# A hybrid decoder layer on eight cores: two column tiles as one group, and seven more prefetch slots in dead columns of h

## The chip, the cores and the metric

The kernel runs on all 8 cores of one Trainium2 chip. Each core computes 64 of the 512 tokens with a full copy of the weights; the cores don't talk to each other. The metric is the device time of the slowest core, in us, as the median of several runs. Engines are named TensorE (PE), VectorE (DVE), ScalarE (ACT) and SyncE (SP), which issues nearly all loads.

## The reference

One decoder layer in float32, D = 2048, 512 tokens:

```
h = RMSNorm(x); p = h @ W_in
y = concat[ SSD(z, xbc, dt), DSA(q, k, v, q_idx, k_idx, w_idx), ShortConv(b, c, h) ] @ W_out;  x = x + y
x = x + ( silu(conv3(h2 @ W_gate)) * (h2 @ W_up) ) @ W_down,   h2 = RMSNorm(x), d_ff = 5632
```

SSD is Mamba-2's scan: 16 heads of 64, 2 groups, state 128, a causal convolution of width 4 with SiLU over x, B and C, a D skip, a SiLU(z) gate and a grouped RMSNorm. DSA scores the keys with a small indexer, keeps 128 per query and attends with 8 heads. Shapes and types of the change are those of the reference; nothing of the computation is changed.

## The kernel before

**Numbers.** Each float32 matrix is split in a high part (rounded to the type that TensorE multiplies fast) and the low rest, and a product is three matmuls: high·high, high·low, low·high. So every weight goes through three engines.

**Units.** All weights are cut in 394 units of 128 partitions × 1024 float32 (4 KB per partition, 512 KB). SP loads a unit into a slot (line 420), ACT writes the high part (`high(n)`, line 753), DVE the low part by subtraction (`low(n)`, line 1049, "the split" below), PE multiplies (`unit(n)`, lines 445 to 468) and counts it in `w_used`. Four high/low buffers lie between DVE and PE (`NW = 4`), so the split of unit n waits until unit n − 4 has been used. ACT and DVE run three units ahead of PE (`AHEAD = 3`), and after their part of unit n + 3 they do the other work that is written down for step n in `side(n)`; PE does its `side(n)` right behind unit n. Each engine's order is thus fixed by hand: what waits in a side step holds all later units of that engine.

**Slots.** A slot is free once DVE's split of its unit is done. `BEFORE[n]` names the unit whose slot unit n takes. 7 slots (`raw`) serve from the start, 9 more come with unit 59, when attention is finished, 3 with unit 93 (SSD's buffers of x and state) and one with unit 104. SP issues in order of n. So unit n is issued after the split of unit n − 7, later n − 16, n − 19, and from 110 on n − 20.

**Order of the groups.** misc and b (units 0 to 5), qi, q and k (to 29), v (30 to 37), xs0 to xs3 (38 to 45), xs4 to xs7 mixed with c and z0 (46 to 65; xs6 is units 56 and 59, xs7 61 and 64), z1 (66 to 73), sch, scc, scb (74 to 97), four groups out of 8 units (98 to 129), eleven pairs of gate and up, 8 units each (130 to 305), four groups down of 22 (306 to 393). An xs unit covers 128 columns and 8 k-tiles with all 512 tokens; most others cover 512 columns and 2 k-tiles with the core's own 66 tokens. So h (`hhi`, `hlo`, 16 k-tiles × 512 tokens each) is needed whole until xs7, and after it only in its last 72 columns.

**SSD.** For each xs tile t the lists XPAD, XSILU, XTR, XDD and XSTATE give the steps in which DVE scales it by rstd and convolves it (`taps`, `last_taps`), ACT applies SiLU, PE transposes it, DVE multiplies it by dt and by the decay weights, and PE adds it to the state. The steps of PE that follow use it: 74 (C·B and C·state), 75 (segment sums), 81 (the diagonal part). SSD's and the feed-forward part's buffers lie over h and over `work`, once those are dead.

Of the kernel before, what the change touches and what calls it, by code (L numbers as in the profile page):

```python
# [170 lines left out]
def hybrid_block(nc, xT, x_own_d, w_all, params, relb, cmats, onehot, cmask_d, valid_d, bias_rows, out):  # L171
# [5 lines left out]
    with ExitStack() as ctx:  # L177
# [24 lines left out]
        with ExitStack() as r:  # L202
            late = r.enter_context(nc.sbuf_tensor("late", [P, 2, KT, T], F32))

        with ExitStack() as r:
            h2hi = r.enter_context(nc.sbuf_tensor("h2hi", [P, KT, OWN], F32R))
            h2lo = r.enter_context(nc.sbuf_tensor("h2lo", [P, KT, OWN], F32R))
            h2pair = r.enter_context(nc.sbuf_tensor("h2pair", [P, KT, 2, OUT], F32R))
            apair = r.enter_context(nc.sbuf_tensor("apair", [P, FT, 2, OUT], F32R))
            fold_r = r.enter_context(nc.sbuf_tensor("fold_r", [P, OUT], F32))  # L210
            down_sb = r.enter_context(nc.sbuf_tensor("down_sb", [P, COLS], F32))
            x2 = r.enter_context(nc.sbuf_tensor("x2", [P, D], F32))
            h2 = r.enter_context(nc.sbuf_tensor("h2", [P, 2, 4, OWN], F32))
            x2sq = r.enter_context(nc.sbuf_tensor("x2sq", [P, COLS], F32))
            gtok = r.enter_context(nc.sbuf_tensor("gtok", [P, 2, COLS], F32))
            utok = r.enter_context(nc.sbuf_tensor("utok", [P, 2, COLS], F32))
            gconv = r.enter_context(nc.sbuf_tensor("gconv", [P, 4, OUT], F32))
            gtap = r.enter_context(nc.sbuf_tensor("gtap", [P, 4, OUT], F32))
            gsilu = r.enter_context(nc.sbuf_tensor("gsilu", [P, 4, OUT], F32))

            r.enter_context(nc.sbuf_tensor("after", [P, 112 + 3344], F32))
            act = r.enter_context(nc.sbuf_tensor("act", [P, 2, 4, OUT], F32))
            res = r.enter_context(nc.sbuf_tensor("res", [P, 2, COLS], F32))
# [47 lines left out]
        hs = late[:, 0, 0:8, 0:P].rearrange("p (g j) n -> p g j n", g=2)  # L271
        seg_l, gmat = late[0:OWN, 0, :, P:P + OWN], late[0:OWN, 0, :, P + OWN:P + 2 * OWN]
        ybuf, ysq = (late[0:OWN, 1, 0:8, c:c + P] for c in (0, 2 * P))
        zs = [wk(R2 + MORE * U, 512, OWN).rearrange("p (t n) -> p t n", t=4), late[0:OWN, 1, 4:8, P:2 * P]]
# [1223 lines left out]
```

## Time and profile before

| what | value |
|---|---|
| median of 3 runs | 828.58 us (828.15 to 828.59) |
| the profiled execution's own time | 829.9 us |
| its span, slowest core (core 1) | 828.1 us |
| span of the other cores | 823.8 to 827.9 us |
| mean granted clock of TensorE | 0.978 to 0.987 of full speed |
| busy: PE, PEld, DVE, ACT | 739.6, 476.2, 641.9, 518.5 us |
| moved by DMA | 215.04 MB in 59994 packets |

Busy times are sums over the instructions of an engine. A busy PE is not PE at its peak, since matmuls overlap. The own time of an execution is some 2 us more than the span from its first to its last instruction. Times inside the execution count from the span's start.

### The profile page before, as it was taken

The numbers are of one execution on the slowest core, as the hardware profiler recorded it, in microseconds if no ns is written. First come the engines' busy times: TensorE is split into PE (matmuls) and PEld (weight loads), VectorE is DVE, ScalarE is ACT, GpSimd is POOL, SyncE is SP. The second block draws the span as 40 slices with busy tenths as digits, with TensorE's granted clock in tenths as the row PEclk, the third lists the DMA queues.
The fourth block names the chain that finished last, engine by engine and source line by source line (L and its number), as shares of the span: only waits on it lengthen the run. The fifth ranks groups of instructions, "written<-read, shape, count | busy, mean of one in ns | idle before, by whom it ended". The sixth has DMA issues, their size and how long they took to land.

```text
span 828.1 us, 9457 instructions; the slowest of 8 cores (823.8 to 828.1 us)
## 1 busy us (share of the span) xinstructions
PE 739.6 (89%) x3277; PEld 476.2 (58%) x3277; DVE 641.9 (78%) x769; ACT 518.5 (63%) x621; POOL 0.2 (0%) x4
## 2 busy tenths in 40 slices
PE   4899999999999999999989999988889887877775
PEld 2677668877788776655555555554455444433332
DVE  4857466965656658998889999988898888878775
ACT  5645454333544436787887777776666776767664
POOL 0000000000000000000000000000000000000000
PEclk9999999999999999999999999999999998999999
DMA  9866553232126956999999999999999999999994
GB/s 264 291 153 203 163 170 100 90 127 90 59 69 203 312 172 224 314 320 332 332 327 328 334 325 340 322 337 314 337 322 330 330 325 337 322 329 334 325 322 159
DMA packets 59994, 215.04 MB, mean 260 GB/s; under 512 B 6958, under 2 KB 7086, under 8 KB 59880
## 3 DMA queue, kind: packets, MB, share of 16 engines
q1 hardware_dynamic: 57968, 210.92, 78.1%
q10 hardware_dynamic: 1978, 3.51, 1.9%
q8 instruction: 26, 0.43, 0.2%
q14 instruction: 22, 0.18, 0.1%
HBM read 213.14 MB, written 1.13 MB: 259 GB/s over the span
## 4 chain that ended last, share of the span: by engine, by line
PE 46%; DMA 33%; DVE 10%; issue 4%; ACT 4%; SPq 2%; DVEq 0%; ACTq 0%
DMA work<-w_all 24%; PE ps L445 13%; PE ps L447 12%; PE ps L446 12%; DMA raw<-w_all 7%; DVE wlo L1049 6%; ACT whi L753 2%; DMA work<-xT 2%; SPq L420 2%; PE ps L533 2%; PE ps L466 1%; PE ps L468 1%; PE ps L621 1%; PE ps L640 1%; PE ps L585 0%
## 5 line engine op out<-in xcount | busy, mean ns | idle before, releaser
L1049 DVE TENSOR_TENSOR wlo<-raw,whi 128x1024 fp32r<-128x1024 f32 x178 | 214.0, 1222 | 104.4 <-ACT whi L753 102.1
L1049 DVE TENSOR_TENSOR wlo<-work,whi 128x1024 fp32r<-128x1024 f32 x216 | 257.4, 1221 | 40.6 <-ACT whi L753 38.5
L753 ACT ACTIVATE whi<-raw 128x1024 fp32r<-128x1024 f32 x178 | 185.9, 1056 | 157.0 <-PE ps L447 130.3
L753 ACT ACTIVATE whi<-work 128x1024 fp32r<-128x1024 f32 x216 | 224.1, 1056 | 70.1 <-DMA work<-w_all 40.9
L466 PE MATMUL ps<-wlo,apair 128*64 128x512 f32 x176 | 74.9, 429 | 34.6 <-DVE wlo L1049 33.5
L445 PE MATMUL ps<-whi,hhi 128*128 128x512 f32 (+3 forms) x256 | 101.7, 397 | 0.4 <-DVE wlo L1049 0.4
L447 PE MATMUL ps<-whi,hlo 128*128 128x512 f32 (+3 forms) x256 | 99.3, 388 | 0.0
L446 PE MATMUL ps<-wlo,hhi 128*128 128x512 f32 (+3 forms) x256 | 98.7, 386 | 0.0
L445 PE MATMUL ps<-whi,h2hi 128*66 128x512 f32 x176 | 72.3, 411 | 24.5 <-DVE wlo L1049 23.6
L445 PE MATMUL ps<-hhi,whi 128*128 128x512 f32 x176 | 72.5, 412 | 14.4 <-DVE wlo L1049 12.8
L466 PE MATMUL ps<-wlo,h2pair 128*64 128x512 f32 x176 | 72.0, 419 | 2.8 <-DVE wlo L1049 2.5
L446 PE MATMUL ps<-hlo,whi 128*128 128x512 f32 x176 | 70.7, 402 | 0.0
L447 PE MATMUL ps<-whi,h2lo 128*66 128x512 f32 x176 | 70.7, 401 | 0.0
L446 PE MATMUL ps<-wlo,h2hi 128*66 128x512 f32 x176 | 70.6, 401 | 0.0
L447 PE MATMUL ps<-hhi,wlo 128*128 128x512 f32 x176 | 70.6, 401 | 0.0
L468 PE MATMUL ps<-whi,apair 128*128 128x512 f32 x172 | 69.2, 402 | 0.0
L468 PE MATMUL ps<-whi,h2pair 128*128 128x512 f32 x165 | 66.0, 400 | 0.0
L466 PEld LDWEIGHTS ps<-wlo,apair 128*64 128x64 f32 x176 | 24.2, 137 | 72.1 <-DVE wlo L1049 67.2
L445 PEld LDWEIGHTS ps<-whi,h2hi 128*66 128x66 f32 x176 | 24.4, 139 | 49.7 <-DVE wlo L1049 36.4
L445 PEld LDWEIGHTS ps<-whi,hhi 128*128 128x128 f32 (+3 forms) x256 | 42.1, 164 | 18.1 <-issue 3.5
L447 PEld LDWEIGHTS ps<-whi,hlo 128*128 128x128 f32 (+3 forms) x256 | 41.9, 164 | 15.9
L446 PEld LDWEIGHTS ps<-wlo,hhi 128*128 128x128 f32 (+3 forms) x256 | 42.1, 164 | 14.0 <-issue 0.3
(221 smaller groups left out, 805.0 us busy)
## 6 DMA issues: line engine op xcount, KB each, us to landing
work<-w_all SPq DMA_DIRECT2D x216, 512.0 KB, 18.7
raw<-w_all SPq DMA_DIRECT2D x178, 512.0 KB, 16.6
work<-xT SPq DMA_DIRECT2D x8, 512.0 KB, 15.3
work<-bias_rows ACTq DMA_DIRECT2D x16, 66.0 KB
bias_rows<-work ACTq DMA_DIRECT2D x1, 595.0 KB
x<-x_own ACTq DMA_DIRECT2D x1, 528.0 KB
cm<-cmats ACTq DMA_DIRECT2D x1, 384.0 KB
out<-res ACTq DMA_DIRECT2D x3, 128.0 KB, 7.1
```

The lines of the kernel that those rows point to most:

```text
L420: sy.dma_start(raw_slot(n), w_all[n]).then_inc(raw_loaded[SLOT[n]], 16)
L445: M(dst, a_hi_, b_hi, start=first, stop=False)
L446: M(dst, a_hi_, b_lo, start=False, stop=False)
L447: return M(dst, a_lo_, b_hi, start=False, stop=last)
L466: ins = M(bank(b, OUT), pair[:, k, 0, :], wlo[:, s, w], start=False, stop=False)
L468: ins = M(bank(b), both, whi[:, s, w], start=False, stop=k == last_k)
L533: return nc.tensor.transpose(dst, src, C("ident", rows))
L621: M(bank(4, OWN), qT[rows, h // 2, :], kT[rows, h // 2, :], start=True, stop=True).then_inc(att_s, 1)
L640: ins = M(bank(6 + t // 4, c0=(t % 4) * P, n=P), btok[:, t // 4, c, :], xdd[:, t % 2, c, :], start=c == 0, stop=c == NCH - 1)
L753: A(whi[:, n % NW, :], raw_slot(n), ACT.Copy).then_inc(hi_ready, 1)
L1049: V.tensor_tensor(wlo[:, n % NW, :], raw_slot(n), whi[:, n % NW, :].bitcast(F32), ALU.subtract).then_inc(lo_ready, 1)
```

## The change

- xs6 and xs7 become one group, `xy`: its four units (57, 59, 62, 64) cover both tiles' 256 columns and 4 k-tiles each. After unit i of xy the k-tiles 4i to 4i + 3 of h are needed only in their last columns.
- Seven slots are added in the first 256 columns of h, four k-tiles of `hhi` or `hlo` each (`SIDE`: unit, then the xy unit that it waits for and the quarter of rows). They come with units 77, 78, 81, 82, 86, 87 and 90. A load into such a slot writes 4 pieces of 1 KB per partition in place of one of 4 KB. Unit n is then issued after the split of n − 23 (91 to 100), n − 26 (104 to 113) and n − 27.
- The feed-forward part's `apair` grows over the same columns; six of the seven slots are given up one by one, at the start of gate 1, 3, 5, 7, 9 and down 0. Of 27 slots 21 remain. In all 50 loads go into the seven slots, 43 of them units of number 100 or more.
- The three late slots come with units 101 to 103 and the last one with 114.
- xs6's and xs7's steps move behind unit 64 (the X lists); xs7 has an accumulator of its own. SSD's further steps move by 1 to 3 units.
- The four groups out begin with two units each, then follow the rest of each.
- SSD's and the feed-forward's buffers lie in the last 256 columns of h and in `work`, some in broken views. `x_own` is loaded as 66 × 16 rows of 512 B instead of 66 of 8 KB. Twelve semaphores of q and k become six.

```diff
-    g += [("xs", j, 2) for j in range(8)] + [("c", 0, 4), ("z", 0, 8), ("z", 1, 8)]
+    g += [("xs", j, 2) for j in range(6)] + [("xy", 0, 4), ("c", 0, 4), ("z", 0, 8), ("z", 1, 8)]
...
-                [("xs", j, i) for j in range(4, 8) for i in range(2)], [0, 2, 1, 2, 1, 2, 1, 2])
-UNITS += [(_kind, _j, _i) for _kind, _j, _n in GROUPS[HEAD + 4 + 8 + 2:] for _i in range(_n)]
+                [("xs", j, i) for j in (4, 5) for i in range(2)] + [("xy", 0, i) for i in range(4)], [0, 2, 1, 2, 2, 1, 2, 1])
+UNITS += [(_kind, _j, _i) for _kind, _j, _n in GROUPS[HEAD + 4 + 7 + 2:HEAD + 4 + 7 + 6] for _i in range(_n)]
+UNITS += [("out", j, i) for j in range(NOUT) for i in range(2)]
+UNITS += [("out", j, i) for j in range(NOUT) for i in range(2, KT // 2)]
+UNITS += [(_kind, _j, _i) for _kind, _j, _n in GROUPS[HEAD + 4 + 7 + 6 + NOUT:] for _i in range(_n)]
...
+    elif _kind == "xy":
+        _b = [1, 0]
...
-LATE = 4
-NSLOT = NRAW + MORE + LATE
-N_MORE, N_LATE, N_LAST = 59, 93, 104
 AHEAD = 3
+
+N_MORE, N_STATE, N_DIAG = 59, 101, 114
+SIDE = {77: (0, 0), 78: (0, 4), 81: (1, 1), 82: (1, 5), 86: (2, 2), 87: (2, 6), 90: (3, 3)}
+NSIDE = NRAW + MORE + len(SIDE)
+NSLOT = NSIDE + 4
+_fresh = list(range(NRAW)) + list(range(N_MORE, N_MORE + MORE)) + list(SIDE) + [N_STATE, N_STATE + 1, N_STATE + 2, N_DIAG]
+_until = [NU] * NSLOT
+for _s, (_u, _q) in enumerate(SIDE.values()):
+    if _q < 5:
+        _until[NRAW + MORE + _s] = FIRST["gate", 2 * _q + 1]
+    elif _q == 5:
+        _until[NRAW + MORE + _s] = FIRST["down", 0]
...
+        while _until[SLOT[_held[0]]] <= _n:
+            _held.pop(0)
...
-XPAD = [40, 42, 44, 46, 50, 55, 60, 65]
-XSILU = [41, 43, 45, 47, 51, 56, 61, 68]
-XTR = [41, 43, 45, 48, 52, 57, 62, 69]
-XDD = [42, 44, 46, 49, 53, 58, 63, 70]
-XSTATE = [42, 44, 46, 50, 54, 59, 64, 72]
+XPAD = [40, 42, 44, 46, 50, 55, 65, 67]
+XSILU = [41, 43, 45, 47, 51, 56, 68, 70]
+XTR = [41, 43, 45, 48, 52, 57, 69, 71]
+XDD = [42, 44, 46, 49, 53, 58, 70, 72]
+XSTATE = [42, 44, 46, 50, 54, 59, 71, 74]
...
+        H2 = 256
+        hs = late[:, 0:8, H2:H2 + P].rearrange("p (g j) n -> p g j n", g=2)
+        gmat, seg_l = late[0:OWN, KT:2 * KT, H2:H2 + OWN], late[0:OWN, KT:2 * KT, H2 + OWN:H2 + 2 * OWN]
+        ybuf = late[0:OWN, 8:16, H2:H2 + P]
+        zs = [wk(R2 + MORE * U, 512, OWN).rearrange("p (t n) -> p t n", t=4), late[0:OWN, 4:8, H2:H2 + P]]
+        cbm = small[0:OWN, 1008:1008 + 2 * OWN].rearrange("p (g t) -> p g t", g=2)
+        cacc7 = late[:, 28:30, 0:H2]
...
+        h2hi, h2lo = (late_r[:, 0:KT, c:c + OWN] for c in (H2, H2 + OWN))
+        h2 = late[:, 0:8, H2 + 2 * OWN:H2 + 3 * OWN].rearrange("p (s j) t -> p s j t", s=2)
+        gconv, gtap = (late[:, r:r + 4, H2 + 2 * OWN:H2 + 2 * OWN + OUT] for r in (8, 12))
+        h2pair = late_r[:, KT:2 * KT, H2:H2 + 2 * OUT]
+        x2 = late[0:OWN, KT:2 * KT, H2 + P:T]
+        apair = late_r[:, 0:FT // 2, 0:H2]
+        utok = late[:, 28:32, 0:H2].rearrange("p (s r) n -> p s r n", s=2)
...
+            if i < NSIDE:
+                r = 4 * list(SIDE.values())[i - NRAW - MORE][1]
+                return late[:, r:r + 4, 0:H2]
+            return wk(R2 - U if i == NSLOT - 1 else (i - NSIDE) * U, U)
+        def like_slot(x, n):
+            return x.rearrange("p (r c) -> p r c", r=4) if NRAW + MORE <= SLOT[n] < NSIDE else x
...
-                if n == N_LATE:
+                if n in SIDE:
+                    sy.wait_ge(w_used, INDEX["xy", 0, SIDE[n][0]] + 1)
+                if n == N_STATE:
 
                     sy.wait_ge(state_acc, 8)
                     sy.wait_ge(xdd_ready, 8)
-                if n == N_LAST:
+                if n == N_DIAG:
 
                     sy.wait_ge(ydiag_ready, 1)
                     sy.wait_ge(skip_added, 1)
                 if BEFORE[n] >= 0:
 
                     sy.wait_ge(lo_ready, BEFORE[n] + 1)
-                sy.dma_start(raw_slot(n), w_all[n]).then_inc(raw_loaded[SLOT[n]], 16)
+                sy.dma_start(raw_slot(n), like_slot(w_all[n], n)).then_inc(raw_loaded[SLOT[n]], 16)
...
+                if kind == "xy":
+                    for c in range(2):
+                        b = BANKS[kind, j][c]
+                        if i == 0:
+                            pe.wait_ge(bank_read[b], ORDINAL[kind, j][c])
+                        for kk in range(4):
+                            k, w = 4 * i + kk, slice((2 * kk + c) * P, (2 * kk + c + 1) * P)
+                            ins = three(bank(b), whi[:, s, w], wlo[:, s, w], hhi[:, k, :], hlo[:, k, :], k == 0, k == KT - 1)
                     ins.then_inc(w_used, 1)
...
-                if n == 74:
+                if n == 76:
...
-                if n == 75:
+                if n == 77:
...
-                A(whi[:, n % NW, :], raw_slot(n), ACT.Copy).then_inc(hi_ready, 1)
+                A(like_slot(whi[:, n % NW, :], n), raw_slot(n), ACT.Copy).then_inc(hi_ready, 1)
...
-                if n in (69, 73):
-                    g = (n - 69) // 4
+                if n in (70, 75):
+                    g = (n - 70) // 5
                     sc.wait_ge(state_acc, 4 * g + 4)
-                    wait_group(sc, "xs", 7)
+                    wait_group(sc, "xy", 0)
...
-                if n in (66, 75):
-                    g = (n - 66) // 9
+                if n in (66, 77):
+                    g = (n - 66) // 11
+                    if g:
+                        sc.wait_ge(yoff_ready, 1)
...
-                    sc.dma_start(x2[0:OWN, :], x_own_d).then_inc(xo_loaded, 16)
+                    sc.dma_start(x2, x_own_d.rearrange("t (j n) -> t j n", n=P)).then_inc(xo_loaded, 16)
...
-                V.tensor_tensor(wlo[:, n % NW, :], raw_slot(n), whi[:, n % NW, :].bitcast(F32), ALU.subtract).then_inc(lo_ready, 1)
+                V.tensor_tensor(like_slot(wlo[:, n % NW, :], n), raw_slot(n), like_slot(whi[:, n % NW, :].bitcast(F32), n), ALU.subtract).then_inc(lo_ready, 1)
...
-                    wait_group(ve, "xs", t)
-                    b = BANKS["xs", t][0]
+                    key, c = (("xs", t), 0) if t < 6 else (("xy", 0), t - 6)
+                    wait_group(ve, *key)
+                    b = BANKS[key][c]
                     ve.wait_ge(conv_done, t + 2)
                     V.tensor_tensor(cpad[:, 3:], bank(b), rstd[:, :], ALU.mult).then_inc(bank_read[b], 1)
-                    wait_read(ve, "xs", t)
-                    ve.wait_ge(conv_silu, t + 2)
-                    taps(cpad, 3, T, cacc, t, conv_done, t < 7)
+                    wait_read(ve, *key, c)
+                    ve.wait_ge(conv_silu, min(t, 6) + 2)
+                    if t < 7:
+                        taps(cpad, 3, T, cacc, t, conv_done, t < 6)
+                    else:
+                        taps(cpad, 3, T, cacc7, 7, conv_done, False, halves)
+                if n == XPAD[6] + 1:
+                    last_taps(cpad, 3, T, cacc, 6, conv_done)
                 if n == XPAD[7] + 1:
-                    last_taps(cpad, 3, T, cacc, 7, conv_done)
+                    last_taps(cpad, 3, T, cacc7, 7, conv_done, halves)
```

## Rows read from the trace of the kernel before

**Rows 1.** Page: DMA rows, 40 slices of 20.7 us: busy tenths, GB/s.

```profile
DMA  9866553232126956999999999999999999999994
GB/s 264 291 153 203 163 170 100 90 127 90 59 69 203 312 172 224 314 320 332 332 327 328 334 325 340 322 337 314 337 322 330 330 325 337 322 329 334 325 322 159
```

**Rows 2.** The chain that ended last, from 500 to 828 us, by line.

```profile
by line: DMA work<-w_all 60.1%; DMA raw<-w_all 17.9%; DVE wlo L1049 5.4%; SPq L420 4.7%; ACT whi L753 3.6%; issue 1.4%; PE ps L466 1.4%; PE ps L468 1.0%; PE ps L737 0.3%; ACT down_sb L993 0.3%; DVE gtap L1324 0.3%; DVE gconv L1325 0.3%; DVE
```

**Rows 3.** DMA queue of the weights, 0–290, 0–340, 500–800 us: packets, MB, share.

```profile
q1 hardware_dynamic: 12282, 44.74, 48.8%
...
q1 hardware_dynamic: 15245, 55.54, 51.3%
...
q1 hardware_dynamic: 26968, 98.21, 99.5%
```

**Rows 4.** Weight issues, us to landing: 0–290, 290–340, 130–180 us; 600–790 us.

```profile
raw<-w_all SPq DMA_DIRECT2D x66, 512.0 KB, 5.0
work<-w_all SPq DMA_DIRECT2D x12, 512.0 KB, 7.2
...
work<-w_all SPq DMA_DIRECT2D x17, 512.0 KB, 6.7
raw<-w_all SPq DMA_DIRECT2D x7, 512.0 KB, 5.0
...
raw<-w_all SPq DMA_DIRECT2D x9, 512.0 KB, 3.3
...
DMA to landing us min/median/max: 17.5/19.4/21.5
```

**Rows 5.** Timeline: DVE's copy of an up group (two in succession).

```profile
464.07 0.68 DVE L1317 COPY utok<-ps 128x512 f32<-128x512 f32 x1
...
486.89 0.68 DVE L1317 COPY utok<-ps 128x512 f32<-128x512 f32 x1
```

**Rows 6.** Splits on DVE (line 1049) started by 290, 310, 340 us: busy (count).

```profile
0.00:290.00 290.00, 75.47 (x63) 0.99 0.54 164
0.00:310.00 310.00, 82.57 (x69) 0.99 0.54 165
0.00:340.00 340.00, 101.19 (x84) 0.99 0.55 172
```

**Rows 7.** Timeline of ACT: splits of units 61 and 68, with idle time before.

```profile
285.01 1.04 ACT L753 ACTIVATE whi<-work 128x1024 fp32r<-128x1024 f32 x1
308.86 1.06 ACT L753 ACTIVATE whi<-raw 128x1024 fp32r<-128x1024 f32 x1 [2.88 <-PE ps L447]
```

**Rows 8.** Stretches (busy PE, PEld, DVE, ACT), and DVE's timeline: xs7's convolution and products.

```profile
290.00:300.00 10.00, 10.00 (x49) 7.87 (x48) 6.63 (x8) 2.92 (x4) 0.00 (x0) 1.00 0.44 144
310.00:330.00 20.00, 19.67 (x107) 12.00 (x106) 17.92 (x19) 14.01 (x18) 0.00 (x0) 1.00 0.65 212
...
311.09 0.68 DVE L1188 TENSOR_TENSOR work<-ps,rstd 128x512 f32<-128x512 f32 x1
311.81 0.49 DVE L1059 TENSOR_SCALAR work<-work,pc 128x512 f32<-128x512 f32 x1
312.33 0.75 DVE L1060 SCALAR_TENSOR_TENSOR work<-work,pc 128x512 f32<-128x512 f32 x1
...
320.25 0.28 DVE L1164 TENSOR_TENSOR work<-ps,small 66x128 f32<-66x128 f32 x1
320.45 0.68 DVE L1166 TENSOR_TENSOR work<-ps,small 128x512 f32<-128x512 f32 x1
```

**Rows 9.** DMA queues and issue, 1–10 us (parameters), 98–105 us (bias tiles).

```profile
q10 hardware_dynamic: 144, 0.15, 5.2%
...
pc<-params ACTq DMA_DIRECT2D x1, 147.5 KB, 4.6
...
q1 hardware_dynamic: 268, 0.97, 45.1%
q10 hardware_dynamic: 326, 0.51, 26.0%
```

More of the change, by code:

```diff
@@ L202, in hybrid_block @@
         with ExitStack() as r:
-            late = r.enter_context(nc.sbuf_tensor("late", [P, 2, KT, T], F32))
+            late = r.enter_context(nc.sbuf_tensor("late", [P, 2 * KT, T], F32))
         with ExitStack() as r:
[L206 to L223, printed above, removed]
+            late_r = r.enter_context(nc.sbuf_tensor("late_r", [P, 2 * KT, T], F32R))
         def C(name, n=P):
@@ L269, in hybrid_block @@
         ntmp, qsq = wk(R2 + 4400, T), wk(R2 + 3336, 512, OWN)
[L271 to L274, printed above, removed]
-        cbm = late[0:OWN, 1, 8:10, 0:OWN]
-        ynorm = late[:, 0, 8:16, 0:OWN].rearrange("p (g j) t -> p g j t", g=2)
@@ new lines, in hybrid_block @@
+        cbm = small[0:OWN, 1008:1008 + 2 * OWN].rearrange("p (g t) -> p g t", g=2)
+        cacc7 = late[:, 28:30, 0:H2]
+        x2sq, ysq = (late[0:OWN, r:r + 2, 0:H2].rearrange("p r (a n) -> p r a n", n=P) for r in (28, 30))
+        ynorm = late[:, 16:24, H2:H2 + OWN].rearrange("p (g j) t -> p g j t", g=2)
+        schs, scbt, prod = late[0:SCW, 0:4, H2:H2 + P], late[0:OWN, 0:4, H2:H2 + P], late[0:SCW, 4:8, H2:H2 + P]
+        scu, sct = late[:, 24:28, H2:H2 + OWN], late[:, 28:32, H2:H2 + OWN]
@@ L282, in sm @@
+        down_sb = wk(3076, COLS)
+        gtok, res = (wk(3588, 2 * COLS).rearrange("p (s n) -> p s n", s=2) for _ in range(2))
+        gsilu = wk(4612, 4 * OUT).rearrange("p (j t) -> p j t", j=4)
+        fold_r = wk(4868, OUT)
         def sm(at, n, rows=P):
@@ L461, in pair_unit @@
                     w = slice(kk * COLS, (kk + 1) * COLS)
-                    both = pair[:, k, :, :].rearrange("p s t -> p (s t)")
+                    both = h2pair[:, k, :] if kind == "up" else apair[:, k // 2, (k % 2) * P:(k % 2 + 1) * P]
                     if k == 0:
                         M(bank(b), both, whi[:, s, w], start=True, stop=False)
-                    ins = M(bank(b, OUT), pair[:, k, 0, :], wlo[:, s, w], start=False, stop=False)
+                    ins = M(bank(b, OUT), both[:, 0:OUT], wlo[:, s, w], start=False, stop=False)
                     if k:
@@ L719, in side @@
                     for p in range(4):
-                        ins = M(bank(5, c0=p * OUT, n=OUT), utok[:, g % 2, p * P:(p + 1) * P], fold_r[:, :], start=True, stop=True)
+                        ins = M(bank(5, c0=p * OUT, n=OUT), utok[:, g % 2, p // 2, (p % 2) * P:(p % 2 + 1) * P], fold_r[:, :], start=True, stop=True)
                     ins.then_inc(gu_tr, 1)
@@ L809, in side @@
                 if n == 29:
-                    sc.wait_ge(q_ss, 1)
-                    rsqrt(qrs, qss, 1.0 / HD, q_r0)
+                    sc.wait_ge(qk_ss, 1)
+                    rsqrt(qrs, qss, 1.0 / HD, qk_r0)
                 if n == 32:
-                    sc.wait_ge(q_tr, 1)
-                    A(qT.rearrange("p j t -> p (j t)"), bank(4, n=4 * OWN), ACT.Copy, scale=par("gq")).then_inc(q_copied, 1)
+                    sc.wait_ge(qk_tr, 1)
+                    A(qT.rearrange("p j t -> p (j t)"), bank(4, n=4 * OWN), ACT.Copy, scale=par("gq")).then_inc(qk_copied, 1)
                 if n == 29:
@@ L881, in side @@
                         sc.wait_ge(b_own, t + 1)
-                    A(convT[:, t % 2, :], cacc, ACT.Silu, bias=par("cb", t)).then_inc(conv_silu, 1)
+                    if t < 7:
+                        A(convT[:, t % 2, :], cacc, ACT.Silu, bias=par("cb", t)).then_inc(conv_silu, 1)
+                    else:
+                        A(halves(convT[:, 1, :]), cacc7, ACT.Silu, bias=par("cb", 7)).then_inc(conv_silu, 1)
                 if n == 57:
@@ L1443, in lay_out @@
             w_all[u] = split(w[:, OFF_C:OFF_C + 2 * P], 4)
+        elif kind == "xy":
+            w_all[u] = split(w[:, OFF_XS + 6 * P:OFF_XS + 8 * P], 4)
         elif kind in at:
```

154 lines of the change are left out of this document (80 added, 74 removed).

## The prediction, made before the changed kernel was run

> **What bounds the kernel now.** I read the page first. Its slices of DMA and GB/s [rows 1] split the execution in three: up to about 270 us the DMA engines are mostly idle, from about 270 to 340 us they are busy on and off, and from 340 us to the end they are at 9 in every slice with about 330 GB/s. All of the weight stream goes over one queue: 98.21 MB in the 300 us from 500 to 800 us [rows 3], which is 0.327 MB per us, or 1.60 us for a unit of 0.524 MB. The chain from 500 us on [rows 2] is 78% weight DMAs. A unit lands 19.4 us after its issue in that stretch [rows 4], so some 12 units are in flight: the slots are not what is short there, the rate of the DMA engines is.
>
> Before that the computation is slower than the stream. A pair of a gate and an up group (16 units) takes 486.89 − 464.07 = 22.8 us [rows 5], or 1.43 us per unit, so the engines gain 0.17 us per unit on the stream and overtake it near 510 us, where the chain turns to DMA. What counts is therefore how many units have landed when the stream becomes continuous. Everything after that is a fixed number of bytes at a fixed rate.
>
> By 290 us the queue had moved 44.74 MB, by 340 us 55.54 MB [rows 3]. In units, less the 8 of x: 77.3 and 97.9. Fifty us of full rate would have been 31.2 units; 20.6 came. The missing 10.6 units are 17 us of idle DMA. They are idle for want of slots: by 290 us 78 units had been issued and 24 more by 340 us [rows 4], while the subtraction that frees a slot had started 63 and 84 times [rows 6]. The head of issue is always 16 units in front of it, from unit 93 on 19 and 20.
>
> **The change part by part.**
>
> *Seven slots.* Loads 77, 78, 81, 82, 86, 87 and 90 go into new memory. The first pair waits for unit 57 (the first of xy). The counter of used units reaches 58 when the split of unit 61 may start, at 285.0 us [rows 7]; before, unit 76 was issued at 285.9 us. Units 81 and 82 wait for unit 59, 86 and 87 for 62, and 90 for 64, which was finished by 308.9 us [rows 7]. Unit 91 then needs unit 68's split instead of 75's. So by 311 us the head of issue is 91 instead of 84. In the 24 us from 285 us 15 units are to be moved, 1.6 us each, which the stream can just do. That is up to 7 units × 1.60 = 11.2 us, of 17 us idle. SP is in order: behind each gate all later loads wait. But each gate opens with the unit whose split would have let the load of the next old slot go anyway, within a unit.
>
> *xs6 and xs7 as one group.* The same 96 matmuls and the same 4 loads, in another order. Both tiles are complete only after unit 64, so xs6's convolution moves from side step 60 to 65 and 66. It is one product with rstd, one scaling and three multiply-adds: 0.68 + 0.49 + 3 × 0.75 = 3.4 us of DVE, and 0.28 + 0.68 = 1.0 us for its two products with dt and the weights [rows 8]. From 290 to 300 us, where this work lies now, the DVE was busy for 6.6 of 10 us; from 310 to 330 us for 17.9 of 20 us [rows 8]. So 4.4 us of work go where 2.1 us of idle time lie. There are also new waits: z1's first unit (66) uses bank 1, which is now read only by that product, behind unit 68's split: 1.05 + 1.22 + 0.68 us after unit 64, less the 1.4 us of unit 65, so PE stands some 1.6 us with the z1 and sch units queued behind it, and the state of xs6 at step 71 waits for a DVE step queued behind the split of unit 73. The wait of z1's activation for yoff lies on ACT ahead of the split of unit 81 and ends with PE's step 76. I take all together at 4.5 us later for every split from unit 77 on; the bounds are 2.3 us (all idle time used) and 8 us (idle time and both waits not overlapped). By itself this costs nothing at the end, since computation has the time until 510 us. Its price is that slots come free later while the stream still needs them.
>
> *What the two give together at 340 us.* Before, 84 splits had started by 340 us, at about 1.6 us each; 4.5 us late they are 81. From unit 104 on the lead is 26 (27 from 115), so some 106 units are issued, against 102. The units in flight were 102 − 97.9 = 4.1; the queue keeps the engines busy with about 2 (a landing in an almost empty queue takes 3.3 us [rows 4]). So 104.2 have landed, 6.3 more than before: 6.3 × 1.60 = 10.1 us. With the splits 8 us late, head and landings are 2 units less: 6.9 us.
>
> *Rows of 1 KB.* The seven slots lie in 4 rows of 256 columns: each partition's 4 KB arrive as 4 pieces. Going through the slot table, 50 loads use them and 43 of these come at unit 100 or later, where the stream is continuous. The trace has no 1 KB piece. Nearest is the parameter load (147.5 KB in 128 rows, 1.18 KB each): 5.2% of 16 engines × 9 us = 7.5 us for 0.15 MB, 50 us per MB [rows 9]. The weight queue in 500 to 800 us: 99.5% of 4800 us for 98.21 MB, 48.6 us per MB [rows 3]. By bytes that is 3%, 0.05 us a load and 2 us in all. By pieces (58 ns each, 4 for 4 KB against 199 ns) it is 17%, 0.28 us and 12 us. The bias tiles (2 KB rows) cost 26% of 112 us for 0.51 MB, 57 us per MB, beside 52 in the weight queue of the same window [rows 9]; 10% for halving would be 30% for quartering, 0.48 us and 21 us. Below, it is nothing, if what the engines wait for is memory. I stay near the row that is nearest in size, 0.065 us a load, 2.8 us.
>
> The Trainium skill (DMA: Bandwidth & Descriptors, "Why small descriptors are slow") puts about 3 cycles on every packet beside one cycle per 32 bytes. As an estimate from that page, 4 × 35 against 131 cycles, 7% or 4.7 us in place of 2.8, and 821.6 + 1.9 = 823.5 for the time. It speaks against the change, and the parameter row (3% more per MB) agrees in direction but with less.
>
> *x_own* goes as 66 × 16 pieces of 512 B instead of 66 rows of 8 KB: at 58 ns a piece 61 us on 16 engines, 3.8 us, against 1.6 us for 0.54 MB at 48.6 us per MB, so 0 to 2.2 us; taken 0.3 us, as the pieces are half as long as the priced ones.
>
> *At nothing:* the later gates of units 101 and 114 (the lead of 23 and 26 opens them with splits 78 and 88, past the state and diagonal steps at 74 and 84; if one were late, SP would hold all loads for that time, 0.6 units per us). The retiring of slots from unit 146 (27 down to 21, above the 20 of before and the 12 in flight). The new order of out (the first quarter of each of the four groups needs only attention's y, so SSD's y is due 6 units later; without this the 4.5 us would meet unit 100). Broken views on DVE and ACT: a product with three-level operands takes 0.68 us, like the plain one [rows 8]. The merged semaphores: same waits in the same order.
>
> **Sum.** −10.1 + 2.8 + 0.3 = −7.0 us against this execution's own 829.9 us (span 828.1), 822.9; the median of the runs stands 1.3 lower, so 821.6.
>
> **Rivals.**
> *A, the memory bounds, small pieces are free:* the slots' whole gain, 828.6 − 10.1 = 818.5. For it: the parameter row is hardly dearer per MB. The Trainium skill (HBM Reference, head table) has two cores share one memory domain; by that rule pieces only fill waiting time. No row here separates memory from engines. 0.18.
> *B, the pieces cost by number (the other side):* 12.1 + 2.2 against 10.1, so 828.6 + 4.2 = 832.8. It decides from 0.23 us a load. For it: the 2 KB rows. Against: the parameter row. 0.12, including the dearer end near 839.
> *C, the SSD stretch starves the stream:* DVE and PE waits of 8 us and more after unit 65, 6.9 − 3.1 gives 824.8, and 12 us (4.7 units less than forecast) would leave no gain, 829.1. For it: DVE is already 90% busy there. Against: idle time of 2.1 us remains to be used, and nothing but the xs6 work is added. 0.15.
> *D, the change does not do what it says:* a gate on xy opens late and SP holds everything; no gain, 828 to 829. Against: the times of [rows 7]. 0.05.
> *Forecast:* 819.5 to 824.5, 0.50.
>
> The range: from A's 818 less 1 us for the rate, 817, to between C and B, 829.5. A difference of 0.2% (1.7 us, under 826.9 or over 830.2) is about what this measurement can tell from no change. Faster: A, forecast, most of C, 0.80. Same: D, the tail of C and B's cheap edge, 0.10. Slower: 0.10.
>
> **What would show it.** At 310 us 91 issued instead of 84, and at 340 us some 55.54 + 3.3 MB moved by the weight queue. DMA slices at 9 from about 285 us on, save single gaps before 345 us. The chain turns to DMA some 65 units later than now, near unit 280. The rate from 500 to 800 us: 98.21 MB less about 1% by my price, less 4% by B's. The splits from unit 78 on 4.5 us later. Wrong would be: gaps in the slices after 345 us (C), or the same bytes at 340 us as before (D), or a rate below 0.320 MB per us (B).

## The result and the profile after

The changed kernel takes 832.21 us (median of 5 runs, four of them from 830.35 to 833.19), the kernel before 828.58 us (827.66 to 829.55). Some executions of either kernel fall into a slower state, in which the cores of one die run at a lower clock (here one of the five, 869.55 us): medians include them, and the ratios and intervals leave them out, so that a ratio can differ by 0.1% from the quotient of the two medians beside it. The ratio is 1.0043 with a 95% interval of 1.0027 to 1.0058: slower by 3.6 us, where 7.0 us less were forecast. The profiled execution took 830.35 us; its slowest core (core 7) has a span of 828.6 us. That is only 0.5 us more than the span of before, so what follows from these two traces has to add up to about nothing and not to 3.6 us.

The slices of the changed kernel, as in [rows 1]:

```profile
DMA  8975561332227996999999999999999999999993
GB/s 253 311 174 187 167 196 55 115 114 81 74 76 241 315 301 210 295 306 312 314 330 311 318 312 333 311 331 324 318 333 315 334 313 337 320 335 325 325 316 140
```

The slices are counted from 1. The DMA engines are now full from slice 14 (270 us) on, with one gap at slice 16 (310 to 331 us). But in the twelve slices from 331 to 580 us they carry 295, 306, 312, 314, ... GB/s where before it was 314, 320, 332, 332, ...: as busy as before, with fewer bytes.

Issues by 310 us and the weight queue's packets, MB and share in 0–310, 0–340, 340–500 and 500–800 us, in the changed kernel:

```profile
raw<-w_all SPq DMA_DIRECT2D x67, 512.0 KB, 4.9
work<-w_all SPq DMA_DIRECT2D x18, 512.0 KB, 7.5
late<-w_all SPq DMA_DIRECT2D x7, 512.0 KB, 6.8
...
q1 hardware_dynamic: 16962, 52.06, 52.4%
...
q1 hardware_dynamic: 19514, 59.06, 54.3%
...
q1 hardware_dynamic: 22596, 49.57, 98.5%
...
q1 hardware_dynamic: 33188, 97.07, 99.5%
```

The same queue in the kernel before, 340–500 us:

```profile
q1 hardware_dynamic: 14202, 51.71, 98.4%
```

So 92 loads (67 + 18 + 7) were issued by 310 us, and at 340 us 59.06 MB had moved against 55.54 [rows 3]: 3.52 MB, 6.7 units or 10.7 us ahead. From there the lead melts: 49.57 against 51.71 MB in 340 to 500 us (4.1 units, 6.5 us), 97.07 against 98.21 [rows 3] in 500 to 800 us (2.2 units, 3.5 us). At 800 us 0.24 MB of it are left, 0.7 us. The share of busy time did not change in either stretch. What changed is the engine time of a megabyte: 98.5% of 16 × 160 us for 49.57 MB is 50.9 us, before 48.7 us.

The chain of the changed kernel from 500 to 828 us, as in [rows 2]:

```profile
by line: DMA work<-w_all 28.2%; DMA raw<-w_all 15.1%; DMA late<-w_all 12.6%; DVE wlo L1095 8.3%; PE ps L496 6.9%; PE ps L498 5.1%; PE ps L475 3.3%; issue 3.0%; ACT whi L793 2.9%; PE ps L476 2.8%; PE ps L477 2.8%; SPq L450 2.3%; PE ps L761 0
```

DMA is 56% of it instead of 78%: the computation holds the lead longer, and then the stream, slower than before, decides all the same. Followed back from the end, the chain's first long piece of DMA starts at 594.6 us.

Splits started by 310, 340 and 400 us, as in [rows 6], and the stretch 310 to 330 us (busy PE, PEld, DVE, ACT), as in [rows 8]:

```profile
0.00:310.00 310.00, 84.90 (x70) 1.00 0.57 177
0.00:340.00 340.00, 99.32 (x82) 0.99 0.58 182
0.00:400.00 400.00, 144.69 (x121) 0.99 0.65 201
...
310.00:330.00 20.00, 16.44 (x73) 10.97 (x72) 16.03 (x20) 11.20 (x17) 0.00 (x0) 0.83 0.66 210
```

Before, PE was busy for 19.67 of these 20 us and DVE for 17.92. DVE was not filled up by the added work, as the forecast had it. Both engines stand, waiting for each other, and PE's granted clock is 0.83 of full speed where it was 1.00. The waits of the changed kernel from 300 to 345 us (total, times, longest):

```profile
DVE wlo L1095 <- ACT whi L793: 13.7, 7, 4.4
ACT whi L793 <- PE ps L477: 11.7, 10, 4.5
...
PE ps L680 <- DVE work L1212: 2.9, 1, 2.9
...
PE ps L475 <- DVE work L1235: 1.8, 1, 1.8
```

Line 680 is the state of an xs tile, waiting 2.9 us for its product with dt; line 475 waits 1.8 us for bank 1. The kernel before has neither wait: its PE never stands longer than 0.3 us there. Two PE waits hold units 66 and 72, and with them ACT and DVE three units ahead. What follows the second is seen in windows of 2 us, from 316 to 328 us (PE, PEld, DVE, ACT, POOL, clock):

```profile
316.00:318.00 2.00, 1.40 (x6) 0.54 (x5) 1.97 (x3) 0.72 (x1) 0.00 (x0) 1.00 0.63 182
318.00:320.00 2.00, 0.00 (x0) 0.00 (x0) 2.00 (x4) 0.00 (x0) 0.00 (x0) 0.85 0.52 152
320.00:322.00 2.00, 1.68 (x8) 1.68 (x9) 0.27 (x1) 1.64 (x4) 0.00 (x0) 0.50 0.68 240
...
326.00:328.00 2.00, 2.00 (x10) 1.15 (x9) 0.79 (x1) 1.51 (x3) 0.00 (x0) 0.94 0.75 260
```

PE stands for 2.9 us, and its clock is at 0.50 (1.2 of 2.4 GHz) until 326 us. All eight cores show it: their mean clock over 310 to 330 us is 0.91 on seven and 0.83 on this one, so 1.8 and 3.4 us of full speed are gone. In the kernel before it is 1.00 on every core.

### The profile page after: what moved, and what is told of

It is laid out like the page before. It is cut to its first block, busy times and chain, and to the rows that moved or that the text cites. A ratio compares the mean times of both kernels' runs of the same rounds, so it can differ in the third digit from the quotient of the medians.

```text
span 828.6 us, 9458 instructions; the slowest of 8 cores (825.1 to 828.6 us)
## 1 busy us (share of the span) xinstructions
PE 739.1 (89%) x3277; PEld 475.1 (57%) x3277; DVE 640.1 (77%) x769; ACT 518.0 (63%) x621; POOL 0.2 (0%) x4
## 4 chain that ended last, share of the span: by engine, by line
PE 52%; DMA 24%; DVE 13%; issue 5%; ACT 4%; SPq 1%; DVEq 0%; ACTq 0%
PE ps L475 14%; PE ps L477 13%; PE ps L476 13%; DMA work<-w_all 11%; DVE wlo L1095 8%; DMA raw<-w_all 6%; DMA late<-w_all 5%; PE ps L496 3%; PE ps L498 2%; ACT whi L793 2%; DMA work<-xT 2%; PE ps L573 2%; SPq L450 1%; PE ps L680 1%; PE ps L661 1%
## 5 line engine op out<-in xcount | busy, mean ns | idle before, releaser
L1095 DVE TENSOR_TENSOR wlo<-work,whi 128x1024 fp32r<-128x1024 f32 x187 | 224.2, 1223 | 42.9 <-ACT whi L793 41.5
L793 ACT ACTIVATE whi<-work 128x1024 fp32r<-128x1024 f32 x187 | 194.7, 1056 | 67.3 <-DMA work<-w_all 37.0
L496 PE MATMUL ps<-wlo,late_r 128*64 128x512 f32 x352 | 148.1, 428 | 38.8 <-DVE wlo L1095 37.6
L498 PE MATMUL ps<-whi,late_r 128*128 128x512 f32 x337 | 136.0, 403 | 0.0
L496 PEld LDWEIGHTS ps<-wlo,late_r 128*64 128x64 f32 x352 | 48.6, 138 | 107.4 <-DVE wlo L1095 96.3
L475 PE MATMUL ps<-whi,late_r 128*66 128x512 f32 x176 | 71.6, 407 | 21.1 <-DVE wlo L1095 20.2
L498 PEld LDWEIGHTS ps<-whi,late_r 128*128 128x128 f32 x337 | 65.6, 195 | 20.8 <-issue 3.3
L476 PE MATMUL ps<-wlo,late_r 128*66 128x512 f32 x176 | 70.3, 399 | 0.0
L477 PE MATMUL ps<-whi,late_r 128*66 128x512 f32 x176 | 70.1, 398 | 0.0
L1095 DVE TENSOR_TENSOR wlo<-late,whi 128x1024 fp32r<-128x1024 f32 x50 | 60.7, 1222 | 8.8 <-ACT whi L793 8.5
L793 ACT ACTIVATE whi<-late 128x1024 fp32r<-128x1024 f32 x50 | 52.4, 1055 | 13.9 <-PE ps L477 8.3
```

The lines of the kernel that those rows point to most:

```text
L475: M(dst, a_hi_, b_hi, start=first, stop=False)
L476: M(dst, a_hi_, b_lo, start=False, stop=False)
L477: return M(dst, a_lo_, b_hi, start=False, stop=last)
L496: ins = M(bank(b, OUT), both[:, 0:OUT], wlo[:, s, w], start=False, stop=False)
L498: ins = M(bank(b), both, whi[:, s, w], start=False, stop=k == last_k)
L793: A(like_slot(whi[:, n % NW, :], n), raw_slot(n), ACT.Copy).then_inc(hi_ready, 1)
```

## The experiments

The chips differ by some us (before takes 822 us on those used here), so every ratio is against the kernel before as it was timed together with the experiment. Experiments 1 to 4 were timed together, 5 to 8 together on another chip, 9 to 11 together on that same chip. The side loads meant below are those into the seven new slots. By the slot table, 23 of the 43 late ones are among units 105 to 199, which land from 340 to 500 us, 17 among units 200 to 384, which land from 500 to 800 us.

**1. The kernel before, with the same 43 loads in pieces of 1 KB.** The four quarters are exchanged on both sides, so that they stay separate pieces.

```diff
+                dst, src = raw_slot(n), w_all[n]
+                if n in PIECES:
+                    dst = dst.rearrange("p (r c) -> p r c", r=4)[:, ::-1, :]
+                    src = src.rearrange("p (r c) -> p r c", r=4)
-                sy.dma_start(raw_slot(n), w_all[n]).then_inc(raw_loaded[SLOT[n]], 16)
+                sy.dma_start(dst, src).then_inc(raw_loaded[SLOT[n]], 16)
```

> The kernel before, unchanged but for 43 weight loads (the same unit numbers, 100 and up, that use the side slots in the changed kernel): each writes its 4 KB per partition as 4 pieces of 1 KB, in reversed order, and the weights are laid out to match, so all results are the same. Theory P (a 1 KB piece costs engine time by number: the change lost in 340 to 800 us about 6 of its 6.7 units, 0.25 us for each of 43 loads): +9 to +12 us, 838 to 841, and the weight queue moves under 98 MB in 500 to 800 us. Theory M (memory is what bounds, pieces are free, and the change lost its gain to its later SSD and the fuller queue): within 2 us of before.

832.19 us, ratio 1.0123 (1.0110 to 1.0136), so 10.1 us, or 0.235 us a load. The forecast's 0.065 us is refuted, and with it rival A, in which memory hides the pieces. The time is that of the slowest core; the median over all cores and runs rose from 818.2 to 826.7 us, 0.20 us a load.

**2. The change without the seven slots.** xy, the moved steps, the new order of out and the buffers stay; the late slots come with 94 and 107.

```diff
-N_MORE, N_STATE, N_DIAG = 59, 101, 114
-SIDE = {77: (0, 0), 78: (0, 4), 81: (1, 1), 82: (1, 5), 86: (2, 2), 87: (2, 6), 90: (3, 3)}
+N_MORE, N_STATE, N_DIAG = 59, 94, 107
+SIDE = {}
```

> The changed kernel without its seven side slots (SIDE empty, the three late slots with units 94 to 96, the last with 107): the xy group, the moved steps, the new order of out, the broken buffers and the 512 B rows of x_own remain. Theory P: the later splits cost DMA time between 310 and 340 us, 1 to 4.5 us, so 830 to 833, and no loss of rate after 340 us. Theory M: 4 us or more of loss and a stream that stays slower than before after 340 us though no 1 KB piece is left.

828.09 us, ratio 1.0069 (1.0055 to 1.0082): 5.7 us, more than the range expected. The weight queue's row from 0 to 340 us in this kernel:

```profile
q1 hardware_dynamic: 15097, 55.00, 50.6%
```

And in the kernel before (experiment 5):

```profile
q1 hardware_dynamic: 15534, 56.60, 50.7%
```

It is 1.60 MB behind at 340 us, 3.1 units or 4.9 us. Over all eight cores the median is 1.6 MB behind at 340 us and 1.4 MB at 800 us, so the loss is made before the stream is continuous. The 5.7 us are the price of all that this kernel keeps: beside the group also the short rows of x_own, the new order of out, and three late slots that come one unit later than before.

**3. The seven slots given up from unit 165 on.** 24 side loads are left, 17 of them late.

```diff
+RETIRE = 165
+for _s in range(len(SIDE)):
+    _until[NRAW + MORE + _s] = min(_until[NRAW + MORE + _s], RETIRE)
```

> The changed kernel with all seven side slots given up by unit 165 (20 slots from there): some 24 loads of 1 KB pieces instead of 50 and the same early lead. Theory P: 26 loads fewer at 0.25 us each, 6 us less than the change, 825 to 827, provided that by unit 165 the lead needs no more than 20 slots; if it still does, up to 4 us of the lead are lost again. Theory M: like the change, 832.

825.09 us, ratio 1.0030 (1.0012 to 1.0048), no better than the change (1.0031 in experiment 6). The expectation missed. The spans of four cores of this kernel, and core 7's stretch of 440 to 500 us (busy PE, PEld, DVE, ACT; clock, DMA share, GB/s):

```profile
core 3: 813.1 us, clock 0.994
core 4: 812.9 us, clock 0.990
...
core 6: 821.9 us, clock 0.951
core 7: 822.8 us, clock 0.954
...
440.00:500.00 60.00, 57.67 (x232) 35.13 (x231) 56.71 (x66) 47.76 (x51) 0.00 (x0) 0.84 0.90 292
```

Core 7 of the change itself in the same stretch (experiment 6), at about the same clock:

```profile
440.00:500.00 60.00, 57.68 (x232) 35.25 (x231) 55.69 (x65) 47.99 (x52) 0.00 (x0) 0.83 1.01 321
```

Six cores at full clock end at 812.9 to 815.9 us, where the change's cores at full clock (0.98 and more, experiment 6) end at 819.4 to 822.0: there the expected 6 us are gained. On the two cores whose granted clock was 0.84 of full speed in that stretch, the computation falls behind; with 20 slots the stream then stops for want of a free one (0.90 busy), with more slots it does not. The slowest core counts, and ten of the twelve executions have such a pair; the two without one took 819.8 and 820.1 us. So slots beyond the 12 loads in flight also carried the stream over a stretch of low clock, and the remark "at nothing" on their retiring holds for the change (21 slots, late) but not for earlier.

**4. h in two halves of 256 columns,** so that a quarter of rows of one half is contiguous: the seven slots take 4 KB per partition in one piece. All else as in the change, x_own too.

```diff
-            late = r.enter_context(nc.sbuf_tensor("late", [P, 2 * KT, T], F32))
+            late = r.enter_context(nc.sbuf_tensor("late", [P, 2, 2 * KT, T // 2], F32))
...
-                return late[:, r:r + 4, 0:H2]
+                return late[:, 0, r:r + 4, :].rearrange("p r c -> p (r c)")
```

> The changed kernel with h (and all that lies over it) stored as two halves of 256 columns, each with its 32 rows of k-tiles in succession. The seven side slots are then contiguous, and their loads write 4 KB pieces like all others; TensorE reads the 512 columns of h from two pieces of 256, and ScalarE and VectorE write them so. Theory P: the whole gain of the slots comes through: 818 to 820.5, and 51.7 MB or more in 340 to 500 us. Theory M: like the change, 830 to 832. If reading h in two pieces costs TensorE time, the projections before 300 us are longer by that.

817.89 us, ratio 0.9944 (0.9930 to 0.9958): 4.6 us faster than before. The sign is as expected, the gain about half. Against experiment 2 the seven slots, in one piece, are worth 0.0125, 10.3 us. Against the change (1.0031 in experiment 6, on the other chip) the pieces cost 0.0087, 7.1 us, or 0.17 us for each of 43 loads. Reading h in two pieces costs nothing that shows: the split of unit 57, behind the projections, starts at 268.0 us here and at 268.1 us in experiment 6 (medians of the cores).

**5 and 6. The kernel before and the change again,** on the chip of the experiments, without an edit.

> The kernel before without any edit, for a trace from the chip on which the next three run. Its landings, 97 to 101 units by 340 us, and its splits give the baseline for them; all theories expect the same.

822.76 us.

> The changed kernel without any edit, on the same chip as the other runs of this call. Theory P (pieces cost 0.23 us a load, the group's later splits cost some 5 us, the slots bring some 10 us): 3 to 5 us slower than before, and between 340 and 800 us some 6 units fewer than the kernel before. Theory M would need the same rate as before.

824.5 against 822.65 us, ratio 1.0031 (1.0017 to 1.0045), 2.6 us. The weight queue in 340–500 and 500–800 us, first the change, then the kernel before:

```profile
q1 hardware_dynamic: 23135, 50.68, 98.9%
...
q1 hardware_dynamic: 33465, 98.08, 99.9%
```

```profile
q1 hardware_dynamic: 14403, 52.44, 98.6%
...
q1 hardware_dynamic: 27192, 99.02, 99.8%
```

The deficit is 1.76 and 0.94 MB, 5.4 and 2.9 us: 0.23 us for each of 23 loads and 0.17 us for each of 17. By 340 us the change had moved 58.19 MB, 1.59 more than before (56.60), 3.0 units; over all eight cores the median is 4.1 units. On the first chip it was 6.7; but there the program as a whole ran early: the split of unit 57, which the change doesn't touch, started at 268.4 us against 270.8 (medians of the cores), and 2.4 us are 1.5 units.

**7. The kernel before with all 294 loads from unit 100 on in pieces,** the edit of experiment 1 with `PIECES = list(range(100, 394))`.

> The kernel before with all 294 loads from unit 100 on in 4 pieces of 1 KB (weights laid out to match, results the same). If each such load costs 0.235 us more, whatever lies beside it: 69 us more than before. If the price of the 43 came from the mix of piece sizes in the queue (4 KB pieces slowed by small ones), less: the floor of a piece is 46 ns against 159 for 4 KB, 25 ns per 4 KB, 0.20 us a load, 59 us. If memory bounds and hides pieces: under 20 us.

880.3 us, ratio 1.0707 (1.0687 to 1.0726): 57.7 us, 0.196 us a load. The weight queue in 500–800 us:

```profile
q1 hardware_dynamic: 88857, 88.25, 99.9%
```

That is 0.294 MB per us, with the engines full. The packet records show the price too. From 500 to 800 us a 1 KB piece lasts 55.9 ns on average here, a 4 KB piece 197.0 ns in experiment 5; 4 × 55.9 − 197.0 = 26.6 ns for each of a load's 128 partitions over 16 engines is 0.21 us. The shortest records of 512 B, 1, 2 and 4 KB in this case's traces last 25, 44, 81 and 156 ns, which is about 7 ns a packet and 37 ns a KB: the pieces cost by number.

**8. The halves, with xs6's and xs7's steps one unit earlier and x_own in two loads.**

```diff
-XPAD = [40, 42, 44, 46, 50, 55, 65, 67]
+XPAD = [40, 42, 44, 46, 50, 55, 64, 66]
...
-XSILU = [41, 43, 45, 47, 51, 56, 68, 70]
+XSILU = [41, 43, 45, 47, 51, 56, 67, 69]
-XTR = [41, 43, 45, 48, 52, 57, 69, 71]
+XTR = [41, 43, 45, 48, 52, 57, 68, 71]
-XDD = [42, 44, 46, 49, 53, 58, 70, 72]
+XDD = [42, 44, 46, 49, 53, 58, 69, 72]
...
+                    for r0, r1 in ((0, 64), (64, OWN)):
+                        sc.dma_start(x2[r0:r1], xo[r0:r1]).then_inc(xo_loaded, 16)
```

> The version with h in halves, with two edits: the steps of xs6 and xs7 one unit earlier (scaling 64 and 66, SiLU 67 and 69, transposes 68 and 71, products 69 and 72), so that TensorE does not wait at units 66 and 71 for a VectorE step queued behind a split; and x_own loaded by two DMAs of 64 and 2 rows, so that 16 queues share its 512 B pieces instead of 11. If the splits' delay between units 70 and 100 (6 to 8 us against the kernel before) is what took half of the slots' gain: splits 2.5 to 4 us earlier than in the version with halves and 2 to 3 us less time, 0.8 to 1.0% faster than before. If the delay costs nothing: the same as that version, 0.56% faster than before.

813.85 against 822.65 us, ratio 0.9903 (0.9882 to 0.9924): 8.0 us faster by the ratio, and faster than both kernels.

**9 to 11. Steps and x_own by themselves, and the steps without the slots.** The edits are the two halves of experiment 8's, on experiment 4's kernel (9: the steps, 10: x_own) and the steps on experiment 2's kernel (11).

> The halves version (e4) with xs6's and xs7's steps one unit earlier and x_own as in the change (one load of 66 x 16 rows of 512 B). In the run before, earlier steps and a split x_own together gave 4.1 us over the halves alone. Theory S: it is the steps, since they free slots earlier while the stream is not yet continuous; then 3 to 4 us below the halves, 0.990 to 0.992 of before. Theory X: it is x_own, whose late landing makes DVE and PE stand 3.5 us near 390 us; then this one equals the halves, 0.994 to 0.995.

> The halves version (e4) with x_own in two loads (64 and 2 rows, so over 16 engines instead of 11) and the steps of the change. Theory S: the computation has time until the stream is overtaken near 510 us, so a stall near 390 us costs nothing at the end: equal to the halves, 0.994 to 0.995. Theory X: 3 to 4 us below, 0.990 to 0.992.

> The group without the seven slots (e2: 5.7 us slower than before), with xs6's and xs7's steps one unit earlier. No 1 KB pieces. If e2's loss is the delay of the splits between units 66 and 80 (the wait for bank 1, the state of xs6 behind a DVE step), the earlier steps take back some 2 to 3 of the 5.7 us: 1.003 to 1.005 of before. If the loss is in the later coming of the three late slots (units 101 to 103 in e2: 94 to 96 against 93 before) or in x_own, it stays at 1.006 to 1.008.

| kernel | us | ratio to before | with the other half left out |
|---|---|---|---|
| 9: halves, steps | 815.23 | 0.9918 (0.9906 to 0.9931) | 0.9944 in experiment 4 |
| 10: halves, x_own | 816.47 | 0.9936 (0.9923 to 0.9950) | 0.9944 in experiment 4 |
| 11: no slots, steps | 825.69 | 1.0045 (1.0033 to 1.0058) | 1.0069 in experiment 2 |

The steps bring 2.1 us with the slots and 2.0 us without them, both by point values whose intervals just touch. x_own's 0.7 us is within its interval. So it is mostly the steps (theory S), with less than the 3 to 4 us expected. Two things go with them, a wait and a drop of the clock. Core 0 from 300 to 310 and from 310 to 330 us (PE, PEld, DVE, ACT, POOL, clock), in experiment 2:

```profile
300.00:310.00 10.00, 8.22 (x37) 5.12 (x36) 6.32 (x8) 5.22 (x6) 0.00 (x0) 1.00 0.46 144
310.00:330.00 20.00, 16.44 (x80) 10.90 (x79) 16.20 (x20) 11.27 (x17) 0.00 (x0) 0.91 0.59 198
```

and in experiment 11:

```profile
300.00:310.00 10.00, 9.93 (x47) 6.62 (x46) 6.64 (x9) 5.09 (x6) 0.00 (x0) 1.00 0.44 147
310.00:330.00 20.00, 16.64 (x80) 9.37 (x79) 16.48 (x20) 11.51 (x18) 0.00 (x0) 1.00 0.61 216
```

With the earlier steps PE does not stand before unit 66 (9.93 of 10 us busy in place of 8.22), and its clock stays at 1.00 from 310 to 330 us. That holds for all eight cores in experiments 9 and 11; in 2, 4, 6 and the change their mean there is 0.83 to 0.91. Unit 88 is split 2.9 us earlier in 11 than in 2 (medians of the cores, less unit 57's).

Little of these 2.9 us arrives at the end on most cores. The cores whose mean clock is 0.975 or more end at 822.4 us on average in experiment 2 and at 821.7 in 11, which is 4.2 and 4.0 us after those of the kernel before timed with them (818.2 and 817.7). With the slots it is 6.5 us before them in 4 and 7.1 in 9. On such cores the steps bring 0.2 and 0.7 us, with a standard error of about 0.5 (between executions), and not 2. The cores of lower clock end 2.1 us after them in experiment 2 and 2.8 in 4, and as the slowest core counts, the rest of the 2 us goes with these. Core 5, the slowest of experiment 2, shows what they are:

```profile
320.00:340.00 20.00, 17.70 (x99) 12.34 (x100) 13.58 (x16) 10.59 (x15) 0.00 (x0) 0.83 0.77 246
...
400.00:480.00 80.00, 77.45 (x309) 46.55 (x310) 70.73 (x80) 64.72 (x80) 0.00 (x0) 0.81 0.99 330
...
500.00:600.00 100.00, 93.89 (x414) 54.03 (x411) 94.12 (x108) 74.38 (x83) 0.00 (x0) 1.00 1.00 334
```

From the stand of PE on, its clock is at 0.81 for some 160 us. Cores 6 and 7 of experiment 3, cores 0, 1, 6 and 7 of 6 and cores 0 and 1 of 10 show the same stretch, from 320 to past 480 us. Cores below 0.975 are 14 of 40 in experiment 2 and 16 of 48 in 4, none of 128 in the kernel before timed with them; with the earlier steps 4 of 40 in 11 and 2 of 40 in 9, beside 4 of 72 before. That PE's stand sets the long stretch off is likely from this and not shown: in experiment 11 such a stretch begins at 380 us. The kernel before timed with experiment 6 has such cores too, 34 of 88; in experiment 5 their stretch begins at 680 us, where the stream decides, and they end no later than the others.

So of the 5.7 us about 4 are on every core, and the rest, most of which goes with the steps, comes from the cores of lower clock. Kernel 11 against kernel 9 prices the slots once more: 0.0127, 10.4 us.

## Why the prediction was wrong, by its own steps

| term | forecast, us | measured, us | from |
|---|---|---|---|
| seven slots | −11.2 | −10.3 | 4 against 2 (−10.4: 9 against 11) |
| group xy with its later splits, x_own's short rows | +1.4 (11.2 to 10.1, and 0.3) | +5.7 | 2 |
| 1 KB pieces | +2.8 | +7.1 | 6 against 4 |
| sum | −7.0 | +2.6 | 6 (+3.6 on the first chip) |

The measured terms add up by construction, as each is the difference of two neighbouring kernels. Checks from other kernels are −10.4 for the slots (9 against 11) and +10.1 for the pieces (1).

**What bounds the kernel: right.** More bytes by the time when the stream is continuous (the slots) and dearer bytes after it (the pieces) both showed in the time. The turn to DMA came at 594.6 us, by the rate near unit 265, where unit 280 was forecast.

**Seven slots: right.** 92 issued by 310 us (91 forecast), the first DMA slice at 9 from 270 us on, and the price of 11.2 us at most against 10.3. SP stood at the gates on xy three times from 280 to 312 us, 6.3 us in all, and the DMA engines stayed at 0.94 or more from 285 to 310 us, so the gates cost nothing that shows. At 340 us 6.7 units more had moved, as forecast (6.3), but in part by luck: 1.5 of them came from a program that ran early as a whole, and in experiment 6 it was 3.0, with a median of 4.1.

**The 1 KB pieces: this term failed,** with 2.8 us in place of 7 to 10. The forecast had three readings of two rows, 0.05 and 0.28 us a load from the parameter load (by bytes and by packets) and 0.48 from the bias tiles, and stayed near the smallest. That row could not carry it: it is one load of 128 packets, and was read on one core. The eight cores of the same execution give 5.2 to 14.4% for the same 0.15 MB, and core 1, which was read, is the lowest. Core 4 in 1–10 us:

```profile
q10 hardware_dynamic: 144, 0.15, 14.4%
```

The reckoning by number of packets (58 ns each) was the right form: 0.28 us forecast by it, 0.17 (4 and 6), 0.20 (7) and 0.235 us (1) measured, and 0.23 and 0.17 by the bytes of experiment 6. That is rival B, which had a chance of 0.12 and a time of 832.8 us; the measurement is 832.2. B's mechanism was right, and that its number was hit so closely is luck: B took 10.1 us of gain and 12.1 of pieces, measured are 4.6 (10.3 less 5.7) and 7.1.

The Trainium skill's rule (DMA: Bandwidth & Descriptors, "Why small descriptors are slow") gave an estimate of 4.7 us, 0.11 us a load: nearer than the row chosen, and still about half of what experiments 1 and 7 show. Rival A leaned on the Trainium skill (HBM Reference, "Specifications (TRN2)"), by which the two cores of a pair share the bandwidth of one memory domain. If that share were the bound here, the pieces would have been free; experiment 7 shows the bound elsewhere, with the engines 99.9% busy at 88.25 MB in place of 99.02.

**The group xy: this term failed too,** with 1.1 us in place of 5.7. The places were named: the wait for bank 1 was forecast as 1.6 us and is 1.8, and the state of xs6 behind DVE's step was named without a price and is 2.9. Not named at all was the drop of the clock behind the second wait, 1.8 to 3.4 us on every core. The delay was forecast as 4.5 us with a bound of 8. From unit 57 on it is 5.9 us at the split of unit 78, 7.7 at 88 and 8.8 at 100 (medians of the cores, less unit 57's). The forecast read the effect off one instant, 340 us, at which the 26 slots of lead seemed to hide the delay. But a stream that follows the splits by a fixed number of slots gets later with them, with the seven slots as without: the net gain was 4.6 us in experiment 4, not the 10.1, nor the 6.9 of the 8 us bound. That is rival C's mechanism; its case of 8 us left 6.9 us of gain before the pieces, its case of 12 us 10.1 − 4.7 × 1.60 = 2.6. C's sign, gaps after 345 us, did not appear. What makes up the delay can be read from the splits of units 57 to 100 in the change: in this stretch PE stands 6.9 us, before 0.7, and 1.9 us of full speed are lost, before none (medians of the cores). Experiments 9 and 11 take away 2.9 us of the delay and 2 us of the time, the latter mostly on cores of lower clock. Why no more of the 2.9 us arrives stays open, and how the other 3.7 us divide among the remaining waits, the 4.4 us of DVE work among the splits and the late slots was not taken apart.

**x_own** was taken at 0.3 us; experiment 10, which changes only how it is loaded, gives 0.7, no more than the noise.

**"At nothing" was right** for the gates of units 101 and 114: from 325 to 400 us SP waits for splits alone. It was right for the broken views too. The changed kernel's page has the splits into whole and broken slots at one mean (busy, mean ns), on DVE and on ACT:

```profile
L1095 DVE TENSOR_TENSOR wlo<-raw,whi 128x1024 fp32r<-128x1024 f32 x157 | 188.0, 1222 | 94.8 <-ACT whi L793 93.8
...
L793 ACT ACTIVATE whi<-raw 128x1024 fp32r<-128x1024 f32 x157 | 163.2, 1055 | 140.5 <-PE ps L477 121.8
...
L1095 DVE TENSOR_TENSOR wlo<-late,whi 128x1024 fp32r<-128x1024 f32 x50 | 60.7, 1222 | 8.8 <-ACT whi L793 8.5
L793 ACT ACTIVATE whi<-late 128x1024 fp32r<-128x1024 f32 x50 | 52.4, 1055 | 13.9 <-PE ps L477 8.3
```

**The sign by which B was to be known was itself worked out wrongly.** The prediction set "1% fewer bytes in 500 to 800 us" for its own price and 4% for B's. Only 17 of the 43 loads lie in that stretch: 17 × 0.065 us is 0.4% of 300 us, 17 × 0.28 is 1.6%. The measured 1.2% (97.07 against 98.21 MB), which looks like the forecast's, is nearer to B's.

## What to carry to other kernels

When a stream of DMAs is the bound, count its pieces as well as its bytes, and take the price of a piece from many packets on all cores, not from one small load on one core; slots that are contiguous per partition were worth 7 us here with nothing else changed but how h is stored. A prefetch window follows the engine that frees it, so a delay of that engine takes back part of what new slots bring, and a step that moves behind a busy stretch has to be priced by the waits between engines and the clock after them, not by idle time. When the slowest core counts, look at the cores one by one: an edit can help only those of low clock. A test that is to tell two prices apart needs the number of priced events in its own window.

## What the runs showed that was not expected

x_own as 66 × 16 rows of 512 B loads much more slowly beside a full weight queue. Its queue in 368 to 374 us of the kernel before:

```profile
q10 hardware_dynamic: 77, 0.54, 33.7%
```

All of its 0.54 MB arrive in those 6 us. In core 0 of experiment 4, in 372–380, 372–388 and 372–396 us:

```profile
q10 hardware_dynamic: 610, 0.31, 15.9%
...
q10 hardware_dynamic: 927, 0.47, 11.6%
...
q10 hardware_dynamic: 1067, 0.54, 8.8%
```

It takes over 16 us there, though not of engine time: 8.8% of 24 us is 2.1 us, and 33.7% of 6 us above is 2.0. DVE waits for it, with ACT and PE behind:

```profile
ACT late L1014 <- DVE late L1351: 4.1, 1, 4.1
PE ps L584 <- DVE late L1351: 3.9, 1, 3.9
DVE late L1351 <- DMA late<-x_own: 3.5, 1, 3.5
```

In experiment 10, which loads it as 64 and 2 rows, 1002 of 1074 packets are in by 380 us on core 0, on the others 612 to 1006, and no core waits for it. At the end this is worth no more than 0.7 us, since near 390 us the computation still has time. The change itself has no such wait either: there the load is in after 12 to 16 us, in experiment 4 after up to 21. Why it is faster there is not shown.
